# Level products in 64x64 blocks, attention outputs with stationary values, and an earlier first pair in the second mixer

## The diff under test

The level products are made only for the two diagonal 64x64 blocks of each 128x128 tile (levels 0 to 6) and for the one block between them (level 7), in one PSUM bank; they are gathered in `near` and copied into `AT` at the end. The softmax weights are normalised by VectorE (`normal_weights`) before they are transposed. The output matmul has the values stationary and writes transposed outputs to two halves of the partitions, from where ScalarE and VectorE make the halves of the next operand (`weighed`); the `attT` transposes are gone, and two empty turns (`pad`) stand in the plan. In the second block the first pair's exponents and decays, and the copy of `z0`, no longer have the weight halves of the following slots ahead of them.

```diff
-        plan += [("misc", f"G{i}_0"), ("misc", f"G{i}_1"), spare.pop(0)]
+        plan += [("misc", f"G{i}"), spare.pop(0)]
...
-    plan += [("misc", "GX"), ("misc", "attT0"), ("misc", "attT1"), ("misc", "oH0"), ("misc", "oH1")]
+    plan += [("misc", "GX"), ("misc", "pad0"), ("misc", "pad1"), ("misc", "oH0"), ("misc", "oH1")]
...
-        xd1 xd1 PT0 PT1 S2 S3 xT0 xd1 O0 O1 xd1 xd2 PT2 PT3 S4 S5 xd2 O2 O3 xT1 xd2 xT2 xd2 PT4 PT5 xd3 O4 O5
-        xd3 attT0 attT1 xT3 xd3 xd3 z0 xT4 xT5 z0 cs z0 z0 xsT0 xsT2 xsT1 xsT3 cr0 z1 cb0 cb1 cr1
+        xd1 xd1 PT0 PT1 S2 S3 xT0 xd1 O0 xd1 xd2 PT2 PT3 S4 S5 xd2 O2 xT1 xd2 xT2 xd2 PT4 PT5 xd3 O4 pad0
+        xd3 xT3 xd3 xd3 z0 xT4 xT5 z0 cs z0 z0 xsT0 xsT2 xsT1 xsT3 cr0 z1 cb0 cb1 cr1
...
+def weighed_cells(block, g):
+    if block == 0:
+        return (2 * g, 1, 2, 0) if g < 2 else (first_head(0, g) // 2, 1, 1, 1)
+    return (0, 1, 4, 0) if g == 0 else ((g - 2) // 2, 2, 2, 1)
...
             def weigh(layer, g):
-                pe.wait_ge(*AC.at(layer, f"PT{g}"))
-                for i, hd in enumerate(heads):
-                    for k in range(nk):
-                        at = (i * nk + k) * P
-                        mm = pe.matmul(b[:, i * 64:(i + 1) * 64], pt[:, at:at + P],
-                                       va[block][:, k, hd // group, :], start=(k == 0), stop=(k == nk - 1))
+                groups = (g,) if block == 0 else (g, g + 1)
+                for n in groups:
+                    pe.wait_ge(*AC.at(layer, f"PT{n}"))
+                pairs, nk = (2, 1) if g < 2 else (1, 2)
+                for j, n in enumerate(groups):
+                    for m in range(pairs):
+                        cols = slice((j * pairs + m) * P, (j * pairs + m + 1) * P)
+                        for k in range(nk):
+                            for u in range(2):
+                                i = 2 * m + u
+                                at = (i * nk + k) * P
+                                mm = pe.matmul(b[64 * u:64 * u + 64, cols],
+                                               va[block][:, k, (first_head(block, n) + i) // per_kv, :],
+                                               PTx[block][:, n % 2, at:at + P], start=(k == 0), stop=(k == nk - 1))
...
                 elif kind == "PT":
-                    pe.wait_ge(*AC.at(layer, f"p{i}"))
+                    pe.wait_ge(*DV_.at(layer, f"pn{i}"))
...
-                    for n, (hd, t) in enumerate((hd, t) for hd in (2 * pr, 2 * pr + 1) for t in range(NT)):
-                        mm = pe.matmul(b[:, n * P:(n + 1) * P], keys, queries, start=True, stop=True)
+                    for n in range(HG * NT):
+                        if i < 7:
+                            for half in range(2):
+                                own = slice(n * P + half * 64, n * P + half * 64 + 64)
+                                mm = pe.matmul(b[half * 64:half * 64 + 64, n * 64:n * 64 + 64], keys[:, own],
+                                               queries[:, own], start=True, stop=True)
+                        else:
+                            mm = pe.matmul(b[0:64, n * 64:n * 64 + 64], keys[:, n * P:n * P + 64],
+                                           queries[:, n * P + 64:n * P + P], start=True, stop=True)
...
             def weighed(layer, g):                                   # ScalarE
+                tile, step, n, t = weighed_cells(layer[0], g)
+                b = wait_bank(layer, f"O{g}")
+                act.activation(st_hi[:, tile:tile + step * (n - 1) + 1:step, t * P:(t + 1) * P],
+                               b[:, 0:n * P].rearrange("p (k q) -> p k q", k=n), ACT.Copy).then_inc(*AC.mark(f"hi.O{g}"))
...
+                    if i == 7:
+                        act.wait_ge(*DV_.at(layer, "G6"))
+                        for half in range(2):
+                            rows_ = slice(64 * half, 64 * half + 64)
+                            act.activation(AT[rows_, :, 0:2, 64 * half:64 * half + 64], near[rows_, :, :, :], ACT.Copy)\
+                                .then_inc(*AC.mark())
...
-                operand(layer, "attT0")
-                operand(layer, "attT1")
...
                 def decays(hp):
-                    b = wait_bank(layer, f"cr{hp}")
+                    if hp:
+                        split_until(layer, ORD[1].before["misc", f"cr{hp}"] + (2 if hp == 1 else LOOK))
+                    b = misc[ORD[1].turn[f"cr{hp}"] % 4]
...
-                copy_product(layer, "z0", lambda t: zs[:, t, 0:512], ACT.Silu, "x")
+                act.wait_ge(*PE.of("used", BASE[layer] + ORD[1].chunk_end("z0") - 1))
+                for t in range(NT):
+                    act.activation(zs[:, t, 0:512], acc[2 * ORD[1].pair["z0"] + t][:, :], ACT.Silu,
+                                   scale=inv(layer, "x", t)).then_inc(*AC.mark(f"z0.t{t}"))
...
+            def normal_weights(layer, g):                            # VectorE
+                dve.reciprocal(small[:, 176 + c:176 + c + n], small[:, 160 + c:160 + c + n]).then_inc(*DV_.mark())
+                dve.tensor_tensor(v, v, bc(r, [P, n, keys]), ALU.mult).then_inc(*DV_.mark(f"pn{g}"))
+
             def weighed(layer, g):                                   # VectorE
-                dve.tensor_tensor(dst, b[:, 0:n * 64].rearrange("p (h d) -> p h d", h=n), bc(r, [P, n, 64]), ALU.mult)\
-                    .then_inc(*DV_.mark(f"O{g}"))
+                dve.tensor_tensor(lo, b[:, 0:n * P].rearrange("p (k q) -> p k q", k=n), hi.bitcast(F32),
+                                  ALU.subtract).then_inc(*DV_.mark(f"O{g}"))
...
-                            m = masks[:, i, :].rearrange("p (a b q) -> p a b q", a=1, b=1)
-                            dve.copy_predicated(out=dst, mask=bc(m, [P, 2, 2, P]), data=src)\
-                                .then_inc(*DV_.mark(f"G{i}_{pr}"))
+                        m = masks[:, i, :].rearrange("p (a q) -> p a q", a=1)
+                        dve.copy_predicated(out=near.rearrange("p h t q -> p (h t) q"),
+                                            mask=bc(m, [P, HG * NT, 64]),
+                                            data=b[:, :].rearrange("p (a q) -> p a q", q=64))\
+                            .then_inc(*DV_.mark(f"G{i}"))
...
                 row_max(layer, 0)
                 row_max(layer, 1)
+                normal_weights(layer, 0)
+                normal_weights(layer, 1)
                 row_max(layer, 2)
                 row_max(layer, 3)
+                normal_weights(layer, 2)
+                normal_weights(layer, 3)
                 weighed(layer, 0)
-                weighed(layer, 1)
...
-                split_until(layer, ORD[1].before["misc", "cr0"] + LOOK)
                 exponents(0)
```

More of the change, by code:

```diff
@@ L263 @@
     {"cT0": ("st", 0, 2, 1.0), "cT1": ("st", 2, 2, 1.0), "cT2": ("st", 4, 1, 1.0),
[1 row of a table removed]
      "hgT0": ("h", 4, 2, 0.5), "hgT1": ("h", 6, 2, 0.5),
      **{f"yT{i}": ("h", 2 * i, 2, 0.5) for i in range(4)}},
-    {"attT0": ("st", 0, 2, 1.0), "attT1": ("st", 2, 2, 1.0),
-     **{f"ssT{i}": ("h", 2 * i, 2, 1.0) for i in range(4)}},
+    {**{f"ssT{i}": ("h", 2 * i, 2, 1.0) for i in range(4)}},
 )
 NEEDS = (
-    {**{("mla0", i): f"nT{i}" for i in range(4)}, ("uq0", 0): "cT1", ("ukv0", 0): "cT2", ("pa0", 0): "attT1",
+    {**{("mla0", i): f"nT{i}" for i in range(4)}, ("uq0", 0): "cT1", ("ukv0", 0): "cT2", ("pa0", 0): "O5",
      ("pb0", 0): "hgT1", **{("wo0", i): f"yT{i}" for i in range(4)}},
-    {("wo0", 0): "attT1", ("wo0", 2): "ssT1",
+    {("wo0", 0): "O4", ("wo0", 2): "ssT1",
      ("wo0", 4): "ssT3"},
@@ L319, in build @@
         const = sb("const", [P, C_END])
-        masks = sb("masks", [P, 8, P], U8)
+        masks = sb("masks", [P, 7, 64], U8)
         lbs = sb("lbs", [P, 2, HG])
@@ L361, in build @@
         AT = carve(22528, HG, 3, P)
+        near = carve(10240, HG, NT, 64)
         sq = carve(14336, 2, 16, DQK)
@@ L640, in bank_of @@
                     prior = [m for m, v in o.turn.items() if v == u - 4][0]
+                    if prior.startswith("pad"):
+                        prior = [m for m, v in o.turn.items() if v == u - 8][0]
                     who, step = reader(block, prior)
@@ L680, in weigh @@
                 block = layer[0]
-                group = 1 if block == 0 else HB // HKV
-                pe.wait_ge(*AC.at(layer, f"PT{g}"))
+                per_kv = 1 if block == 0 else HB // HKV
+                groups = (g,) if block == 0 else (g, g + 1)
+                for n in groups:
+                    pe.wait_ge(*AC.at(layer, f"PT{n}"))
                 b = bank_of(layer, f"O{g}")
-                pt = PTx[block][:, g % 2, :]
-                h0 = first_head(block, g)
-                heads, nk = (range(h0, h0 + 4), 1) if g < 2 else (range(h0, h0 + 2), 2)
-                for i, hd in enumerate(heads):
-                    for k in range(nk):
-                        at = (i * nk + k) * P
-                        mm = pe.matmul(b[:, i * 64:(i + 1) * 64], pt[:, at:at + P],
```

(94 more changed lines are left out.)

5 lines of the change are left out of this document (1 added, 4 removed), and 1 row of the table OPERANDS.

## What the kernel has to compute

```python
def first_block(...):                        # for each of 2 layers
    h = rms_norm(x, norm_mix[l]);  z = h @ w_in[l]
    c_q, c_kv, k_pe, hq, hf, hi, hg, g_a, g_b = jnp.split(z, offsets, axis=-1)
    y_a = mla_mixer(c_q, c_kv, k_pe, ...) @ w_proj_a[l]       # softmax(q k^T) v, causal
    y_b = hgrn2_mixer(hq, hf, hi, hg, ...) @ w_proj_b[l]      # decayed causal q k^T, times v
    y = jax.nn.sigmoid(g_a) * y_a + jax.nn.sigmoid(g_b) * y_b
    x = x + y @ w_out[l]
    h = rms_norm(x, norm_ffn[l])
    x = x + (jax.nn.silu(h @ w_gate[l]) * (h @ w_up[l])) @ w_down[l]

def second_block(...):                       # for each of 2 layers
    h = h + hybrid_mixer(rmsnorm(h, norm_mix[layer]), ...)    # concat([attn, y]) @ w_out
    h = h + swiglu(rmsnorm(h, norm_ffn[layer]), ...)
```

## The kernel as it stood

| | before |
|---|---|
| time, median of 3 | 1470.82 us |
| the profiled execution, its own time | 1469.74 us |
| its span in the trace | 1467.9 us |
| TensorE matmuls, busy | 1453.4 us (99%), 7538 records |
| TensorE weight loads, busy | 1245.8 us (85%) |
| VectorE, busy | 931.8 us (63%) |
| ScalarE, busy | 801.2 us (55%) |
| granted TensorE clock | 0.999 |
| DMA queue q1 | 244.54 MB, 53.5% of 16 engines |

### Profiler output for the unedited kernel

The page is one execution under the profiler, slowest core; times in us unless marked ns, Lnnn a source line. Parts: engine busy times, 40 slices in busy tenths (PEclk is TensorE's granted clock), DMA queues, the critical chain, the costliest instruction groups (busy, mean ns, idle before and its releaser), DMA issues.

```text
span 1467.9 us, 19466 instructions
## 1 busy us (share of the span) xinstructions
PE 1453.4 (99%) x7538; PEld 1245.8 (85%) x7538; DVE 931.8 (63%) x1293; ACT 801.2 (55%) x1293; POOL 83.0 (6%) x86
## 2 busy tenths in 40 slices
PE   9999999999999999999999999999999999999998
PEld 8888888888888888888888988888888998888886
DVE  5698765565557887655555777655555678755554
ACT  6764454444467644544445786554445687644443
POOL 0112100000002220000000000000000000000000
PEclk9999999999999999999999999999999999999999
DMA  8643456666375445576564443566554444466561
GB/s 289 221 145 114 142 159 199 202 186 187 103 233 166 136 129 159 154 221 196 184 191 135 127 144 115 168 203 205 187 186 127 141 137 140 148 200 187 187 188 55
DMA packets 178699, 245.85 MB, mean 167 GB/s; under 512 B 18976, under 2 KB 130096, under 8 KB 178608
## 3 DMA queue, kind: packets, MB, share of 16 engines
q1 hardware_dynamic: 178416, 244.54, 53.5%
q10 hardware_dynamic: 192, 0.08, 0.0%
HBM read 243.52 MB, written 1.05 MB: 167 GB/s over the span
## 4 chain that ended last, share of the span: by engine, by line
PE 95%; ACT 3%; DVE 1%; issue 1%; DVEq 0%; ACTq 0%
PE acc L552 18%; PE acc L555 18%; PE acc L558 18%; PE misc L552 10%; PE misc L558 10%; PE misc L555 10%; PE misc L651 3%; PE misc L768 2%; PE misc L690 1%; PE misc L896 1%; ACT w_hi L985 1%; PE misc L714 1%; PE misc L659 1%; PE misc L836 1%; DVE w_lo L1378 1%
## 5 line engine op out<-in xcount | busy, mean ns | idle before, releaser
L1378 DVE TENSOR_TENSOR w_lo<-w_raw,w_hi 128x1024 fp32r<-128x1024 f32 (+3 forms) x472 | 558.2, 1197 | 307.0 <-ACT w_hi L985 305.6
L985 ACT ACTIVATE w_hi<-w_raw 128x1024 fp32r<-128x1024 f32 (+3 forms) x472 | 479.2, 1029 | 288.6 <-PE misc L558 164.1
L552 PE MATMUL acc<-w_hi,h_hi 128*128 128x512 f32 (+3 forms) x832 | 208.3, 373 | 3.2 <-ACT h_hi L1024 2.1
L555 PE MATMUL acc<-w_lo,h_hi 128*128 128x512 f32 (+3 forms) x832 | 201.0, 364 | 0.2 <-DVE w_lo L1378 0.2
L558 PE MATMUL acc<-w_hi,h_lo 128*128 128x512 f32 (+3 forms) x832 | 200.7, 364 | 0.0
L552 PE MATMUL misc<-w_hi,h_hi 128*128 128x512 f32 x640 | 175.5, 396 | 0.0
L555 PE MATMUL misc<-w_lo,h_hi 128*128 128x512 f32 x640 | 171.5, 390 | 0.0
L558 PE MATMUL misc<-w_hi,h_lo 128*128 128x512 f32 x640 | 171.5, 390 | 0.0
L555 PEld LDWEIGHTS acc<-w_lo,h_hi 128*128 128x128 f32 x832 | 147.8, 188 | 22.7 <-DVE w_lo L1378 0.7
L558 PEld LDWEIGHTS acc<-w_hi,h_lo 128*128 128x128 f32 x832 | 148.0, 188 | 21.6
L552 PEld LDWEIGHTS acc<-w_hi,h_hi 128*128 128x128 f32 x832 | 142.6, 189 | 23.2 <-ACT h_hi L1024 2.5
(11 more groups left out here) (207 smaller groups left out, 1272.4 us busy)
## 6 DMA issues: line engine op xcount, KB each, us to landing
w_raw<-in_w_in SPq DMA_DIRECT2D x92, 512.0 KB, 4.3
w_raw<-in_w_gate SPq DMA_DIRECT2D x176, 256.0 KB, 2.9
w_raw<-in_w_up SPq DMA_DIRECT2D x176, 256.0 KB, 3.1
w_raw<-in_w_down SPq DMA_DIRECT2D x88, 512.0 KB, 3.7
w_raw<-in_w_out SPq DMA_DIRECT2D x40, 512.0 KB, 3.6
w_raw<-in_w_in SPq DMA_DIRECT2D x32, 388.0 KB, 3.5
w_raw<-in_w_in SPq DMA_DIRECT2D x16, 336.0 KB, 4.2
w_raw<-in_w_proj_a SPq DMA_DIRECT2D x8, 512.0 KB, 4.2
```

Of the source, the lines that this page charges most:

```text
L552: pe.matmul(dst, st[0][:, k, t * P:(t + 1) * P], rhs, start=first, stop=False)
L555: pe.matmul(dst, st[0][:, k, t * P:(t + 1) * P], rhs, start=False, stop=False)
L985: act.activation(w_hi[:, g % RING, 0:w], w_raw[:, g % RING, 0:w], ACT.Copy)\
L1378: dve.tensor_tensor(w_lo[:, g % RING, 0:w], w_raw[:, g % RING, 0:w], w_hi[:, g % RING, 0:w].bitcast(F32), ALU.subtract)\
```

## A guess before measuring

The prediction took TensorE, busy for 99% of the span, to bound the kernel. About 25 us of gains against 4 us of new waits made 1470.8 - 25 + 4, about 1450 us, range 1442 to 1463.

## Measured

Run time went up by 1.0%.

The changed kernel takes 1485.43 us (median of four runs, 1484.97 to 1486.49) against 1470.87 us for the kernel before on the same chip: a ratio of 1.0102, interval 1.0084 to 1.0119. It is 1% slower, where a gain of 1.4% was forecast, and lies outside the range.

What follows compares the result with a forecast made beforehand.

Steps and rivals of the forecast that it cites:

- TensorE bounds the kernel, so what leaves its stream comes off one to one: Whole kernel: TensorE is busy 99% of the span, with 7.3 us of waits, so removed work shortens it almost equally.
- The new wait: 4 us in all, most of it in the second block: Normalisation between softmax and transposes: 1 to 2 us of wait per second-block layer, a little elsewhere, 4 us in all.
- Rates of the small products: Level passes fall from 0.112 to 0.036 us, output passes from 0.108 to about 0.071, by overlap on array halves.
- the 11.4 us forecast for the levels: Level products: 256 passes taking 28.6 us become 480 quarter-size passes taking 17.2 us, a gain of 11.4 us.
- The transposes of the output, 3.6 us: Attention: 32 transposes of the attention output are removed, a gain of 3.6 us.
- The first pair of the second mixer, 2.7 us: First pair of the second mixer: up to 2.7 us of waits go.
- A floor under small passes: Level passes stay near 0.108 us whatever their size: 480 take 51.8 us, kernel about 1488 us; slower had chance 0.05.
- The case of no overlap, 1463.5 us: Small matmuls on separate array halves do not overlap at all: only about 7 us gained, 1463.5 us; no separate chance.
- the 25 us: Whole kernel, gain before new waits: levels 11.4, outputs 7.1, transposes 3.6, first pair up to 2.7, together about 25 us.
- the other 13.4 us of the sum: Gains besides the levels: attention outputs 7.1 us over 192 passes, output transposes 3.6, second mixer's first pair up to 2.7.

## Afterwards

### Why the prediction was wrong

**The main cause.** The kernel got slower because TensorE now waits, in the first block's level stage, for VectorE's normalisation of the softmax weights, and because VectorE was held up in its own queue by a wait for ScalarE's half of the attention output. With nothing but the order of VectorE's steps in that block changed (low half of the output behind the row maximum, normalisation first), the kernel took 1457.5 us in place of 1485.4: these 27.9 us are more than the whole loss of 14.6 us. The first move alone gave 16.7 us of them, to 1468.8.

**TensorE bounds the kernel, so what leaves its stream comes off one to one.** That held for the kernel before and stopped holding with the change: TensorE's work fell by 9.4 us, its idle time rose by 25.0. With the rest of the change in place, the smaller levels were worth 2.3 us; alone they were worth 8.5.

**The new wait: 4 us in all, most of it in the second block.** This is the step that failed, by its first-block part. The prediction saw that the normalisation stands between softmax and transposes, but looked for the trouble in the second block, where that stretch follows directly on the scores, and said of the first that VectorE "is not pressed", since the level copies are halved. In the second block the size was about right: 1 to 2 us a layer were forecast and 2.0 us came, though only 0.4 us of it for the normalisation; the other 1.6 us are for ScalarE's copy of the turned weights, and with the normalisation left out that wait was 2.6 us. In the first block, given "a little", TensorE waited 12.1 us in the first layer and 12.4 us in the second, of which 8.8 and 9.1 us for the normalisation.

VectorE's busy share was the wrong thing to ask for. It had time: between 110 and 160 us it stood idle for 14.0 us, waiting for ScalarE's high half of the output. What mattered was the order of its queue. Before, its output step waited only for TensorE; after, it waited for a ScalarE step that stands behind a softmax, two weight halves and a gate copy, and that softmax waits for VectorE's own row maximum, which stands behind the output step. One turn of this ring takes 12.2 us and the next two 10.8 and 11.6, where TensorE's step takes 8.8 us when nothing holds it. With the multiplication left out and the order kept, the turns still took 10.0 to 10.8 us and the kernel 1475.9 us: a shorter ring that still falls behind TensorE.

**Rates of the small products.** Nearly right where products go to both halves of the partitions: a level pass was put at 0.036 us and took 1.08/32 = 0.034; an output pass was put at 0.071 and took 0.59/8 = 0.074 in the first block and 1.02/16 = 0.064 in the second. The passes of level 7, of the same size but all on one half, took 1.07/16 = 0.067 us, and the sum had not set them apart. The Trainium skill, "TensorE: Matmul & The Clock Gate", section "Why this matters for your kernels", says that small matmuls whose outputs land in distinct column groups gain from running side by side. By that rule the trace agrees: 0.034 us a pass with both halves in turn, 0.067 with one.

**What was left out behind them.** What follows a group of half-width products is longer. A sweep behind a level takes 1.12 us against 0.93 in the first block; that is 3.0 us over 16 levels, about the distance between the 11.4 us forecast for the levels and the 8.5 us measured with the levels alone. The four transposes behind a group of eight output passes take 0.59 us against 0.45, which takes back about half of the 0.25 us that the group itself saves. The Trainium skill, "TensorEngine Tiling (Array Packing)", section "Key Properties", says that a change of tiling mode drains the engine. The trace agrees in this: what stands first behind the half-width products is longer, and the next sweep is not. What the added 0.19 and 0.14 us are made of, no run here shows.

**The transposes of the output, 3.6 us.** They are gone, but the half of them that stood in the first block was worth nothing. There they ran beside ScalarE's copies ahead of the recurrence, and these end last with or without them: from the start of these copies to the recurrence's first product it is 1.81 us in the kernel before and 1.81 us in the kernel with VectorE's order mended, where TensorE now waits 0.9 us.

**The first pair of the second mixer, 2.7 us.** Its wait fell to 0.9 us, not to nothing. Another 2.1 us of waits at the entries to layers of the second block went too, which the prediction did not count.

**The clock, not in the prediction.** Behind waits of 2.8 and 4.6 us in the first layer TensorE ran at 0.51 to 0.62 of its full clock, so mostly at 1.2 instead of 2.4 GHz. The pieces behind the two long waits took 1.17, 1.91 and 1.49 us, then 1.11, 1.91 and 1.94 us; at full clock the same pieces take 0.87, 1.08 and 1.12, and 0.66, 1.08 and 1.12 us. That is 3.6 us for one layer, on top of the waits. It does not follow from the length of the wait alone: in the second layer the clock stayed at 1.00 behind 2.75 us. With the wait at 1.2 us it stayed at 1.00 too.

**The rivals that were named.** A floor under small passes was to give 1488 us. The time came out near that, but the mechanism did not occur: passes took 0.034 us. The agreement of the number is chance. The case of no overlap, 1463.5 us, did not occur either, and it leaves out the prediction's own 4 us of new wait.

**Where the rest of the 25 us went.** Even with VectorE's order mended the gain on the kernel before is 12.8 us. The levels' share of it is 8.5 us; the other 13.4 us of the sum (outputs, transposes, first pair) show as 4.3 us. The traces tell by place. In the first block, from the 32 transposes ahead of the scores to the recurrence's first product, a layer takes 68.5 us before, 64.9 us with the levels alone and 64.8 us with everything and the order mended: the new outputs and the missing transposes gave nothing there. Six groups of output passes save 1.5 us a layer; longer transposes behind five of them cost 0.7, and the first transposes wait 1.2 instead of 0.2 us. In the second block, from a layer's first transposes to its first pair, a layer takes 69.8 us before and 68.3 to 68.4 us after: three groups of output passes save 2.1 us, the eight missing transposes 0.9 and the pair 0.9, against 2.0 us of new waits and some 0.4 us in what follows the groups. These are readings of the chains; no run took one of these terms alone.

### What to carry to other kernels

When a change gives an engine a new partner to wait for, write down the ring of queue orders that it closes (A's step waits for B's, which stands behind a step that waits for A) and add up its steps; a busy share of 60 to 80% says nothing about it. A new step between two old ones belongs where its input is ready and its reader is near, and a step that nobody waits for yet belongs behind those that feed another engine. Work taken from the busiest engine gives nothing where another engine's chain beside it ends later. A wait of some microseconds in front of a busy TensorE can cost as much again in clock: with only the low half moved, in the second layer, the four pieces behind a wait of 2.8 us took 6.5 us in place of 3.7.

### What the runs showed of the hardware

The normalising multiplication reads both operands from SBUF and writes SBUF, 128x512, and takes 0.69 us alone. Where it started beside GpSimd's product of the decays it took much longer. VectorE, then GpSimd, in the kernel after (timeline: start, us, engine, line):

```profile
122.65 1.79 DVE L1488 TENSOR_TENSOR arena<-arena,small 128x512 f32<-128x512 f32 x1
124.36 0.68 DVE L1464 TENSOR_TENSOR arena<-misc,const 128x512 f32<-128x512 f32 x1
```

```profile
122.62 1.27 POOL L1982 TENSOR_TENSOR arena<-arena 128x512 f32<-128x512 f32 x1 [9.11 <-DVE small L1484]
123.97 1.61 POOL L1985 TENSOR_TENSOR arena<-arena 128x512 f32<-128x512 f32 x1
```

The 1.79 us end some 0.55 us after GpSimd's first product does, while the row maximum's first step (L1464), which reads one operand from PSUM, runs beside GpSimd's second product in its usual 0.68 us. With the normalisation moved ahead of the level's operands, away from GpSimd, all 24 multiplications have a mean of 692 ns, against 1128 ns in the changed kernel. The Trainium skill, "SBUF — State Buffer", section "SBUF: two separate sides", tells of a port pair that a VectorE instruction with two operands in SBUF and a GpSimd instruction that reads SBUF take in turn, each for its whole length. By that rule the trace agrees: the multiplication is late by about the length of the GpSimd product that started 0.03 us before it.
